# Two feed-forward stages of a split-precision network: one wide product for the high and the low input, weights rounded by ScalarE

**Profile.** The page is one execution under the profiler, slowest core; times in us unless marked ns, Lnnn a source line. Parts: engine busy times, 40 slices in busy tenths (PEclk is TensorE's granted clock), DMA queues, the critical chain, the costliest instruction groups (busy, mean ns, idle before and its releaser), DMA issues.

```text
span 2627.3 us, 42877 instructions
## 1 busy us (share of the span) xinstructions
PE 2537.1 (97%) x16954; PEld 2169.0 (83%) x16954; DVE 1994.0 (76%) x2454; ACT 1167.0 (44%) x1493; POOL 66.0 (3%) x102
## 2 busy tenths in 40 slices
PE   8999999999999999989999988999999999999998
PEld 5877888888779999678999787888888888888886
DVE  4958777778546886657787756888888888889887
ACT  4354000003421002443003445777777777777766
POOL 0100100000000000000001000000000000000000
PEclk9999999999999999999999898999999999999999
DMA  8714544443215544123454321999899989999996
GB/s 340 284 73 161 192 168 168 168 168 118 107 51 213 190 176 161 65 97 113 176 187 150 113 97 61 374 367 372 335 375 363 377 334 374 364 352 357 365 372 250
DMA packets 90393, 599.66 MB, mean 228 GB/s; under 512 B 9728, under 2 KB 12800, under 8 KB 23552
## 3 DMA queue, kind: packets, MB, share of 16 engines
q1 hardware_dynamic: 77280, 543.20, 55.0%
q0 software_dynamic: 12960, 54.26, 5.8%
HBM read 596.37 MB, written 1.05 MB: 227 GB/s over the span
## 4 chain that ended last, share of the span: by engine, by line
PE 91%; DVE 5%; ACT 2%; DMA 1%; issue 1%; SPq 0%; DVEq 0%; ACTq 0%
PE bank L1109 13%; PE bank L1113 12%; PE bank L1112 12%; PE bank L2209 8%; PE bank L2213 8%; PE bank L2212 8%; PE bank L2240 4%; PE bank L2244 4%; PE bank L507 4%; PE bank L2243 4%; PE bank L1377 1%; ACT arena L1399 1%; PE bank L1356 1%; PE bank L523 1%; DMA ring<-in_stream 1%; PE bank L2222 1%
## 5 line engine op out<-in xcount | busy, mean ns | idle before, releaser
L931 DVE TENSOR_TENSOR ring_part<-ring,arena_part 128x2048 fp32r<-128x2048 f32 (+1 forms) x482 | 1081.3, 2274 | 23.6 <-ACT arena_part L950 9.4
L2522 ACT ACTIVATE arena_part<-ring 128x2048 fp32r<-128x2048 f32 x339 | 647.0, 1920 | 186.4 <-DMA ring<-in_stream 185.5
L1109 PE MATMUL bank<-arena_part 128*128 128x256 f32 (+1 forms) x2184 | 697.3, 319 | 19.4 <-DVE h_part L931 6.4
L1113 PE MATMUL bank<-arena_part,ring_part 128*128 128x256 f32 (+1 forms) x2184 | 693.8, 318 | 0.0
L1112 PE MATMUL bank<-h_part,arena_part 128*128 128x256 f32 (+1 forms) x1656 | 525.9, 318 | 0.0
L1109 PEld LDWEIGHTS bank<-arena_part 128*128 128x128 f32 x2184 | 417.0, 191 | 54.0 <-issue 23.3
L1113 PEld LDWEIGHTS bank<-arena_part,ring_part 128*128 128x128 f32 x2184 | 417.1, 191 | 27.6
L2209 PE MATMUL bank<-arena_part,h_part 128*128 128x512 f32 x896 | 354.1, 395 | 0.0
L2213 PE MATMUL bank<-arena_part,h_part 128*128 128x512 f32 x896 | 349.6, 390 | 0.0
L2212 PE MATMUL bank<-ring_part,h_part 128*128 128x512 f32 x896 | 348.9, 389 | 0.0
L1112 PEld LDWEIGHTS bank<-h_part,arena_part 128*128 128x128 f32 x1656 | 316.5, 191 | 20.5
(11 more groups left out here) (345 smaller groups left out, 2885.8 us busy)
## 6 DMA issues: line engine op xcount, KB each, us to landing
ring<-in_stream SPq DMA_DIRECT2D x515, 1024.0 KB, 4.9
arena<-in_ada_stream POOLq DMA_DIRECT2D x80, 512.0 KB, 4.5
consts<-in_small POOLq DMA_DIRECT2D x1, 2800.0 KB, 11.4
arena<-in_c_rows POOLq DMA_DIRECT2D x2, 1024.0 KB, 6.1
arena<-in_ab_bias POOLq DMA_DIRECT2D x1, 2048.0 KB, 9.5
arena<-in_t_bias POOLq DMA_DIRECT2D x1, 2048.0 KB, 9.5
x_stream<-in_x_t SPq DMA_DIRECT2D x1, 1024.0 KB, 7.5
x_stream<-in_ctx_t SPq DMA_DIRECT2D x1, 1024.0 KB, 9.4
```

Source lines behind the costliest of these rows:

```text
L931: return nc.vector.tensor_tensor(low, value, high.bitcast(F32), ALU.subtract)
L1109: m = nc.tensor.matmul(out_ap, w_high, high, start=start, stop=False)
L1113: return nc.tensor.matmul(out_ap, w_low, high, start=False, stop=stop)
L2522: nc.scalar.activation(high, ring[:, where], ACT.Copy).then_inc(sem("moe_high"), 1)
```

**Old kernel.**

- median of 3 runs: 2628.68 us (2627.20 to 2632.39)
- profiled run, device time: 2629.27 us
- its span in the trace: 2627.3 us, so 1.97 us lie outside
- mean granted clock: 0.985
- busy: PE, DVE, ACT, POOL: 2537.1, 1994.0, 1167.0, 66.0 us
- second feed-forward, PE's first and last product: 805.14 to 997.49 us
- third feed-forward, the same: 1218.78 to 1412.87 us

**Computes.**

```python
def swiglu(h, w_gate, w_up, w_down):
    return (jax.nn.silu(h @ w_gate) * (h @ w_up)) @ w_down
...
x = x + g_m * y                                            # first block, each layer
x = x + g_f * swiglu(modulate(rmsnorm(x, ...), sh_f, sc_f), ffn_w_gate[i], ...)
...
ff = dense_swiglu(h, ff_w_gate[j], ff_w_up[j], ff_w_down[j])   # second block, layer 1
h = layer_norm(ALPHA * h + ff, ln_g[i, 2], ln_b[i, 2])
```

**Patch.** In the second and third feed-forward the high and the low input lie side by side (`in_high` and `act_both`, 512 columns), and a tile takes two matmuls: one of 512 columns, high weights times both, and one of 256, low weights times high input. The bank then holds two halves that must be added. The rest's down product keeps three matmuls. ACT rounds the slots, into three buffers in turn; DVE takes only their low parts. ACT copies one half of each gate and up bank to SBUF, DVE adds the other half and frees the bank, ACT makes the Silu from SBUF, DVE multiplies. The down product is added 512 columns wide, and the two halves of `down_acc` are added once, ahead of the keep. The keep now stands behind the rest's two f, and `next_slots_act` waits for it. In the third stage `shift_stream` moves behind the rest. POOL clears all 4096 columns before both stages.

```diff
@@ split_product
+            if both is not None:
+                whole = (out_ap, w_high, both)
+                half = (out_ap[:, 0:SEQ], w_low, both[:, 0:SEQ])
+                one, two = (whole, half) if start else (half, whole)
+                m = nc.tensor.matmul(*one, start=start, stop=False)
+                if first:
+                    m.then_inc(sem("slots_used"), 1)
+                return nc.tensor.matmul(*two, start=False, stop=stop)
@@ ffn_block_pe
+            def down_product(b, k, tile=None):
+                merged = alone and not rest
+                return split_product(book, w, PS[b][:, 0:512 if merged else cols], ...,
+                                     highs=highs, both=act_both[:, k, :] if merged else None)
@@ new: ffn_alone_act, one block
+            def rounded():
+                slot_high_act(book, todo[0], highs, used=todo.pop(0) - 1, i=i)
...
+            nc.scalar.activation(stats[:, 59:60], small_at("eps")[:, 0:1], ACT.Silu)
+            for f in range(nf):
+                if todo:
+                    rounded()
+                half_taken(silu_buf[f % 2][:, SEQ:])
+                book.eng.wait_ge(*book.freed(book.turn - 1))
+                nc.scalar.activation(silu_buf[f % 2][:, 0:SEQ], silu_buf[f % 2][:, SEQ:], ACT.Silu)\
+                    .then_inc(sem("gated"), 1)
+                half_taken(act_buf[:, SEQ:])
+            book.turn += down_turns
+            while todo:
+                rounded()
@@ new: ffn_alone_dve, one block
+            for f in range(nf):
+                if todo:
+                    slot_low_dve(book, todo.pop(0), highs, i)
+                halves_added(silu_buf[f % 2][:, SEQ:])
+                halves_added(act_buf[:, SEQ:])
...
+                nc.vector.tensor_tensor(act_buf[:, 0:SEQ], silu_buf[f % 2][:, 0:SEQ], act_buf[:, SEQ:], ALU.mult)
...
+            if keep:
+                keep()
+                if between:
+                    between(nf - 1, i)
@@ ffn_dve
+            def keep_all():
+                book.eng.wait_ge(*added)
+                if alone:
+                    nc.vector.tensor_tensor(down_acc[:, :, 0:SEQ], down_acc[:, :, 0:SEQ], down_acc[:, :, SEQ:], ALU.add)\
+                        .then_inc(sem("acc_whole"), 1)
...
+                for c in range(DC):
+                    ins = keep(c)
+                ins.then_inc(sem("kept"), 1)
@@ next_slots_act
             book.eng.wait_ge(*book.freed(book.turn - back))
+            book.eng.wait_ge(sem("kept"), j + 1)
             slot_high_act(book, first, highs, fresh=True)
@@ ffn_act: before_rest (the third stage's shift_stream) now behind the rest
@@ POOL, before the second and before the third
+            nc.gpsimd.memset(down_acc[:, :, :], 0.0).then_inc(sem("acc_cleared"), 1)
```

More of the change, by code:

```diff
@@ L1178, in ffn_block_pe @@
                     for n, b in enumerate(pair):
[L1179 to L1180 removed]
+                        m = up_product(b, k, n * DC + k)
                         if k == DC - 1:
@@ L1216, in ffn_block_pe, with slots_of, ffn_alone_act, half_taken @@
                 w.t += nf * DC // 2
+        def slots_of(j):
+            first = FFN_AT[j]
+            three = slot_high[(first + 1) % 2], slot_high[first % 2], third_high
+            return {first + n: three[n % 3] for n in range(SLOTS_FFN)}
+        def ffn_alone_act(book, nf, n, i, ahead, highs, down_turns=DC):
+            todo = list(range(n + 2, n + ahead))
+            def rounded():
+                slot_high_act(book, todo[0], highs, used=todo.pop(0) - 1, i=i)
+            def half_taken(into):
+                b = book.next_bank()
+                book.eng.wait_ge(full(b), book.filled())
+                nc.scalar.activation(into, PS[b][:, 0:SEQ], ACT.Copy).then_inc(sem("half_taken"), 1)
+            nc.scalar.activation(stats[:, 59:60], small_at("eps")[:, 0:1], ACT.Silu)
[10 more added lines that the diff above has]
+                rounded()
@@ new lines, in ffn_alone_dve, with halves_added @@
+        def ffn_alone_dve(book, nf, n, i, ahead, highs, between=None, keep=None, final=None, chunks=DC):
+            todo = list(range(n + 2, n + ahead))
+            def halves_added(into):
+                b = book.next_bank()
+                book.eng.wait_ge(sem("half_taken"), book.up("half_taken"))
+                nc.vector.tensor_tensor(into, into, PS[b][:, SEQ:], ALU.add).then_inc(free(b), 1)
+            for f in range(nf):
[3 more added lines that the diff above has]
+                halves_added(act_buf[:, SEQ:])
+                book.eng.wait_ge(*book.freed(book.turn - 1))
+                book.eng.wait_ge(sem("gated"), book.up("gated"))
+                nc.vector.tensor_tensor(act_buf[:, 0:SEQ], silu_buf[f % 2][:, 0:SEQ], act_buf[:, SEQ:], ALU.mult)\
+                    .then_inc(sem("multiplied"), 1)
+                book.eng.wait_ge(sem("multiplied"), book.up("multiplied"))
+                high, low = act_both[:, f, 0:SEQ], act_both[:, f, SEQ:]
+                round_dve(book, high, act_buf[:, 0:SEQ])
+                low_dve(low, act_buf[:, 0:SEQ], high).then_inc(sem("act_split"), 1)
+                if between and not keep:
+                    between(f, i)
+            if keep:
+                keep()
+                if between:
+                    between(nf - 1, i)
+            for c in range(chunks):
+                if todo and c % 4 == 0:
+                    slot_low_dve(book, todo.pop(0), highs, i)
+                b = book.next_bank()
+                book.eng.wait_ge(full(b), book.filled())
+                if final:
+                    final(c, b).then_inc(free(b), 1)
+                else:
+                    nc.vector.tensor_tensor(down_acc[:, c, :], down_acc[:, c, :], PS[b][:, :], ALU.add)\
+                        .then_inc(free(b), 1)
```

108 lines of the change are left out of this document (69 added, 39 removed).

**Predicted.** PE's matmul pace was taken to bound the stages; -13.2 (pace) +5.0 (first blocks) +5.6 and +5.9 (ends) +2.5 (clock) = +5.8 on 2629.27 gave 2635.1, as median 2634.5 us, range 2623 to 2644.

**Effect.** About level: a run takes 0.27% more time than it did.

| | before | changed |
|---|---|---|
| median of 6 runs each | 2628.36 us (2627.20 to 2632.39) | 2635.51 us (2633.32 to 2639.27) |
| ratio, with 95% interval | | 1.0027 (1.0017 to 1.0037) |
| span of the profiled run | 2627.3 us | 2631.5 us |

The change makes the kernel 7 us slower, where 2634.5 had been forecast for the median. The profiled runs differ by less (4.2 us): the changed one begins the second stage 1.95 us earlier and needs 1.3 us less behind the third. The first of these is no work of the change: from the first stage's last product to the second's first the profiled run of before takes 139.8 us, and those of the kernels with the change take about 136.4, 138.1 or 139.8 (the changed kernel itself 138.1, and 136.4 when it was run again).

The account below looks back on a forecast made before the run.

Parts of the forecast that it names:

- PE's pace: Feed-forward tiles: a wide and a narrow matmul replace three narrow ones, 13.3 ns less on 496 tiles a stage, -13.2 us.
- first block's wait: First block of both stages: ACT starts late, so PE waits 2.5 us in each, +5.0 us.
- end of the second stage: Behind its last up product: halves, keeps, rounding, low part and finals in one row, 15.1 us instead of 9.5, +5.6.
- end of the third stage: From last up product to the mean's read: halves, keep and two roundings come first, 11.05 us instead of 5.17, +5.9.
- clock and norms behind them: Behind the two stage ends: PE's longer waits bring one more spell at the lower granted clock, +2.5 us.
- I take both at the pace that each has by itself: PE's matmul tiles: alternating 512 and 256 columns keep 226.7 and 120.0 ns, together 346.7 ns a tile.
- the second rival: PE's tiles: narrow matmuls' weight loads hide behind wide ones, another 13.3 ns a tile goes, 2621 us; chance 0.16.
- the fourth: PE's tiles: the wide product saves next to nothing, as with 2.5 ns a matmul, 2645 us; chance 0.04.
- the trip: Loop on ACT and DVE, per f: rounding, low part, half add, Silu and copy take 5.38 us, within PE's 5.55.
- the third rival: Loop on ACT and DVE: the round trip takes 6.1 us instead of 5.38, giving 2643.5 us; chance 0.12.
- The addition of the halves: Both stage ends: DVE adds the two halves of the down sum, estimated 2.2 us, between 1.2 and 3.2.

Follow-up runs that it names:

- the three narrow ones: The changed kernel with each wide matmul made as two of 256 columns, so three narrow ones a tile: ratio 1.0059, 2645.26 us.
- the gate's halves first: The changed kernel with DVE adding the gate bank's halves before taking the slot's low part in each f: ratio 1.0017, 2633.29 us.
- The late keep alone: The kernel before with only the keeps and third stage's shift moved behind the rest, next slots' rounding waiting for the keeps: ratio 1.0017, 2635.45 us.
- the kernel with pairs: The changed kernel with two gate or up tiles issued as wide, wide, narrow, narrow, all but the first sixteen tiles: one run, 2635.04 us.

**Why the prediction was right.**

The forecast was 2634.5, slower with a chance of 0.49, and it came to 2635.51. Step by step, on both stages:

| step | forecast | measured |
|---|---|---|
| PE's pace | -13.2 | -9.3 (9.4 ns on 992 tiles); -9.5 by the three narrow ones |
| first block's wait | +5.0 | +3.0 (1.5 each; both gone with the gate's halves first) |
| end of the second stage | +5.6 | +5.8 |
| end of the third stage | +5.9 | +5.8 |
| clock and norms behind them | +2.5 | +1.95 |
| sum | +5.8 | +7.2; stages +7.6, medians +7.15 |

**PE's pace** was the term that was mis-sized. The step "I take both at the pace that each has by itself" failed: over a block a wide and a narrow matmul in turns take 350.6 ns, not 346.7. The up banks do keep the forecast's pace (347), the gate banks and the down product don't (352 to 353), and no run shows why. Mechanism and sign were right, and the second rival (another 13.3 ns to be had in the wide one's shadow) and the fourth (nothing saved) both fell, the fourth by the three narrow matmuls.

**The first block** was right in place and cause, and 1 us a stage too long: the trip was taken as 5.38 with 0.38 for each small ACT instruction, and is 5.18, since such instructions follow each other faster (814.14 to 814.41 for the copy) than one lasts. Four trips make 0.8 of it; the rest is PE, which itself comes 0.2 us later to that chunk, at 3.9 ns a tile over some 60 tiles. With a shorter trip the running blocks have more spare than counted, and no wait in them, as forecast; the third rival fell with that.

**The two ends** were right to 0.2 us. The addition of the halves, bounded between 1.2 and 3.2, took 2.28. The late keep alone costs 6.4 us in stage lengths (201.72 + 204.86 against 198.53 + 201.66). The ends and what follows them grew by 13.55; the other 7.2 are, by difference and in no run by themselves, the addition in the row (2.28 at each end) and what the clock adds.

**The clock** fell behind the second stage, as forecast; behind the third it only fell earlier, and its cost there is in the +1.20 of the last stretch. The next stage's products, now at full clock, give hardly any of it back: the 288 that follow one another there start within 35.74 us, and within 35.81 before.

Errors of opposite sign met in the sum: a gain 3.9 too large, a wait 2.0 too long, 0.6 too much for the clock. That the time came out within about 1 us of the forecast is in part luck; the ends, which decide that the change loses, were not.

**What to carry to other kernels.**

A change in a loop is paid for at its ends: before work is moved behind the last iteration, write down the row of works that must follow one another there, and who stands in one queue with them. A work that frees a buffer for the next stage (here the keep) belongs where its engine still has cover, since the whole prologue of the next stage hangs on it. And of two steps of an engine, the one that another engine waits for in the same round goes first.

**What the runs showed of the hardware.**

- Two widths in turns don't always keep the pace that each has alone. 226.7 and 120.0 ns were read in stretches of one width, 346.7 together; a matmul of 512 and one of 256 columns in turns took 347 ns in the up banks and 352 to 353 in the gate banks and the down product of the changed kernel, 350.6 over a block. The same down product in the same order took 347 in the kernel with pairs.
- A rounding copy at the head of a loop's body got a table load of 1.28 us of its own, though the function ahead of the loop was a plain one as well. The Trainium skill, "ScalarE activation tables: per-element evaluation and per-set limits", section "Table sets in the compiler and the runtime", says that loads are placed block by block; the load at 810.28, at the head of the body, agrees. The second one, at 813.51 in the same block, that sentence doesn't explain.
- A 128x256 ACT instruction from SBUF took 0.42 us and was followed 0.32 us after its start (813.82 to 814.14); from PSUM 0.36, and 0.27.
